# Pairs of chunks in four SwiGLU stages: one sum and two products moved from VectorE to GpSimd, with the sign taken by ScalarE's copies

### What is the reference?

```python
def _swiglu(x, wg, wu, wd):
    return (jax.nn.silu(x @ wg) * (x @ wu)) @ wd
...
    for l in range(DEPTH_2):
        g = norm_g[l]
        h = _swiglu(_rmsnorm(x, g[0]), ffn_w_gate[l, 0], ffn_w_up[l, 0], ffn_w_down[l, 0])
        x = x + 0.5 * _rmsnorm(h, g[1])
        h = _rmsnorm(x, g[2])
        ...mixer...
        x = x + _rmsnorm(h, g[3])
        h = _swiglu(_rmsnorm(x, g[4]), ffn_w_gate[l, 1], ffn_w_up[l, 1], ffn_w_down[l, 1])
        x = x + 0.5 * _rmsnorm(h, g[5])
```

### What was edited?

In each of the three pairs of the four stages, VectorE's `c_22` (sum for the second tokens) and both products of `pair_hidden` go to GpSimd, as `hidden(p)` in `add_blocks`. The sum there is announced by a semaphore of its own, `c_second`, and `c_ok` counts two steps per pair in place of three. The factor -1 of the products moves into three of ScalarE's copies from PSUM and into VectorE's `c_12`. The waits of the other engines are for the same data as before. The diff, with the repetitions for pairs 1 and 2 and the counts of `c_ok` in TensorE's program left out:

```diff
         c_ok = sem("c_ok")
+        c_second = sem("c_second")
...
-                def copy(o, bank, dst):
+                def copy(o, bank, dst, scale=1.0):
 
                     act.wait_ge(w_used, n + o + 1)
-                    act.activation(dst, ps[:, bank, :], ACT.Copy).then_inc(quad_out, 1)
+                    act.activation(dst, ps[:, bank, :], ACT.Copy, scale=scale).then_inc(quad_out, 1)
...
                 def silu_second(p, o, bank):
-                    act.wait_ge(c_ok, 3 * pair_no(s, p) + 2)
+                    act.wait_ge(c_second, pair_no(s, p) + 1)
                     act.wait_ge(w_used, n + o + 1)
...
-                copy(10, 1, s_5)
+                copy(10, 1, s_5, -1.0)
                 hi(13)
                 silu_first(0)
-                copy(11, 2, u_2)
+                copy(11, 2, u_2, -1.0)
                 hi(14, 15)
-                copy(13, 2, u_3)
+                copy(13, 2, u_3, -1.0)
...
-                def c_22(p):
-                    dve.wait_ge(quad_out, 6 * pair_no(s, p) + 5)
-                    dve.tensor_tensor(s_5, s_5, u_3, ALU.add).then_inc(c_ok, 1)
-
                 def c_12(p, o, bank):
                     dve.wait_ge(w_used, n + o + 1)
-                    dve.tensor_tensor(u_2, ps[:, bank, :], u_2, ALU.add).then_inc(c_ok, 1)
-
-                def pair_hidden(p, t):
-                    dve.wait_ge(quad_out, 6 * pair_no(s, p) + (6 if t else 3))
-                    dve.wait_ge(c_ok, 3 * pair_no(s, p) + (2 if t else 3))
-                    h, v = ((u_2, s_1), (s_5, u_3))[t]
-                    dve.scalar_tensor_tensor(h, h, -1.0, v, ALU.mult, ALU.mult).then_inc(quad_hid, 1)
+                    dve.scalar_tensor_tensor(u_2, ps[:, bank, :], -1.0, u_2, ALU.mult, ALU.add).then_inc(c_ok, 1)
...
                 lo(13, 14, 15)
-                c_22(0)
                 lo(16)
                 c_12(0, 14, 1)
-                pair_hidden(0, 0)
-                pair_hidden(0, 1)
                 lo(17)
...
             def add_blocks(s):
 
                 n = BASE[s]
+
+                def hidden(p):
+                    i = pair_no(s, p)
+                    pool.wait_ge(quad_out, 6 * i + 5)
+                    pool.tensor_tensor(s_5, s_5, u_3, ALU.add).then_inc(c_second, 1)
+                    pool.wait_ge(c_ok, 2 * i + 2)
+                    pool.tensor_tensor(u_2, u_2, s_1, ALU.mult).then_inc(quad_hid, 1)
+                    pool.wait_ge(quad_out, 6 * i + 6)
+                    pool.wait_ge(c_second, i + 1)
+                    pool.tensor_tensor(s_5, s_5, u_3, ALU.mult).then_inc(quad_hid, 1)
+
                 for p in (1, 2):
+                    hidden(p - 1)
                     pool.wait_ge(sum_ok, sum_count(s, p, Q_T1))
                     pool.wait_ge(quad_landed[1], 32 * (pair_no(s, p) + 1))
                     pool.dma_start(b_12, b_22, accum_op=ALU.add).then_inc(t3_landed, 16)
                 pool.wait_ge(sum_ok, sum_count(s, 2, Q_T2))
                 pool.wait_ge(raw_done, n + 29)
                 pool.dma_start(b_21, t_2, accum_op=ALU.add).then_inc(t4_landed, 16)
+                hidden(2)
```

More of the change, by code:

```diff
@@ L1055, in seven @@
                 pair(0, (8, 9, 10, 11, 13, 14, 15), 2, 3, 1, fill_first)
-                pe.wait_ge(c_ok, 3 * pair_no(s, 0) + 1)
+                pe.wait_ge(c_ok, 2 * pair_no(s, 0) + 1)
                 row_first(n + 16, (3, 0))
@@ L1086, in seven @@
                 pair(2, (28, 29, 31, 32, 34, 35, 36), 0, 2, 1, fill_third)
-                pe.wait_ge(c_ok, 3 * pair_no(s, 2) + 1)
+                pe.wait_ge(c_ok, 2 * pair_no(s, 2) + 1)
                 row_first(n + 37, (2, 3))
@@ L1786, in hi @@
                             split(n + o)
-                def copy(o, bank, dst):
+                def copy(o, bank, dst, scale=1.0):
                     act.wait_ge(w_used, n + o + 1)
-                    act.activation(dst, ps[:, bank, :], ACT.Copy).then_inc(quad_out, 1)
+                    act.activation(dst, ps[:, bank, :], ACT.Copy, scale=scale).then_inc(quad_out, 1)
                 def silu_first(p):
-                    act.wait_ge(c_ok, 3 * pair_no(s, p) + 1)
+                    act.wait_ge(c_ok, 2 * pair_no(s, p) + 1)
                     act.activation(s_1, s_1, ACT.Silu, scale=token_factor(s, 0)).then_inc(quad_out, 1)
                 def silu_second(p, o, bank):
-                    act.wait_ge(c_ok, 3 * pair_no(s, p) + 2)
+                    act.wait_ge(c_second, pair_no(s, p) + 1)
                     act.wait_ge(w_used, n + o + 1)
@@ L1835, in seven @@
                 hi(24)
-                copy(22, 0, s_5)
+                copy(22, 0, s_5, -1.0)
                 hi(25)
                 silu_first(1)
-                copy(23, 3, u_2)
+                copy(23, 3, u_2, -1.0)
                 hi(26, 27)
-                copy(25, 3, u_3)
+                copy(25, 3, u_3, -1.0)
                 hi(28, 29)
@@ L1849, in seven @@
                 turned(7, 3)
-                copy(31, 1, s_5)
+                copy(31, 1, s_5, -1.0)
                 hi(34)
                 silu_first(2)
-                copy(32, 0, u_2)
+                copy(32, 0, u_2, -1.0)
                 hi(35, 36)
-                copy(34, 0, u_3)
+                copy(34, 0, u_3, -1.0)
                 hi(37, 38)
@@ L2501, in seven @@
                 lo(25, 26, 27)
-                c_22(1)
                 lo(28)
                 c_12(1, 26, 0)
-                pair_hidden(1, 0)
-                pair_hidden(1, 1)
                 lo(29)
@@ L2516, in seven @@
                 lo(34, 35, 36)
-                c_22(2)
                 lo(37)
                 c_12(2, 35, 1)
-                pair_hidden(2, 0)
-                pair_hidden(2, 1)
                 lo(38)
```

### What did one profiled run look like?

The page is one execution under the profiler, slowest core; times in us unless marked ns, Lnnn a source line. Parts: engine busy times, 40 slices in busy tenths (PEclk is TensorE's granted clock), DMA queues, the critical chain, the costliest instruction groups (busy, mean ns, idle before and its releaser), DMA issues. The chain is left out here.

```text
span 1272.3 us, 17142 instructions
## 1 busy us (share of the span) xinstructions
PE 1254.9 (99%) x6759; PEld 1032.7 (81%) x6759; DVE 971.4 (76%) x989; ACT 743.1 (58%) x922; POOL 154.3 (12%) x132
## 2 busy tenths in 40 slices
PE   8999999999999999999999999999999999999998
PEld 7887788888778888877788887888888887788886
DVE  4487786554799896766898887897976687898895
ACT  4344555444756665756755676565667655755663
POOL 3000099000393000020000000000000200000000
PEclk9999999999999999999999999999999999999999
DMA  9997386556387665572668475865763544578562
GB/s 333 361 402 251 132 281 228 186 188 215 114 291 251 204 189 189 188 206 67 221 211 266 164 214 165 308 206 181 216 200 131 168 149 133 183 247 265 199 171 78
DMA packets 154299, 265.51 MB, mean 209 GB/s; under 512 B 9528, under 2 KB 94836, under 8 KB 152692
## 3 DMA queue, kind: packets, MB, share of 16 engines
q1 hardware_dynamic: 149504, 243.28, 55.9%
q0 software_dynamic: 4352, 21.06, 6.6%
q10 hardware_dynamic: 372, 0.19, 0.1%
HBM read 248.73 MB, written 1.05 MB: 196 GB/s over the span
## 5 line engine op out<-in xcount | busy, mean ns | idle before, releaser
L2172 DVE TENSOR_TENSOR w_lo<-raw,w_hi 128x2048 fp32r<-128x2048 f32 x147 | 340.9, 2324 | 71.7 <-ACT w_hi L1560 71.4
L1560 ACT ACTIVATE w_hi<-raw 128x2048 fp32r<-128x2048 f32 x147 | 280.1, 1910 | 66.2 <-PE ps L763 30.9
L761 PE MATMUL ps<-xT_pair,w_hi 128*128 128x256 f32 x368 | 108.3, 294 | 0.2 <-DVE xT_pair L2561 0.2
L762 PE MATMUL ps<-xT_pair,w_hi 128*128 128x256 f32 x368 | 104.8, 285 | 0.0
L763 PE MATMUL ps<-xT_pair,w_lo 128*128 128x256 f32 x368 | 104.7, 284 | 0.0
L939 PE MATMUL ps<-w_hi,xT_pair 128*128 128x512 f32 x256 | 101.2, 395 | 0.0
L940 PE MATMUL ps<-w_hi,xT_pair 128*128 128x512 f32 x256 | 99.8, 390 | 0.0
L2172 DVE TENSOR_TENSOR w_lo<-arena,w_hi 128x2048 fp32r<-128x2048 f32 x36 | 82.3, 2285 | 10.5 <-ACT w_hi L1756 10.5
L2998 POOL DMA_DIRECT2D arena<-arena x8 | 7.0, 870 | 632.7 <-DVE tmp L2417 632.7
L761 PEld LDWEIGHTS ps<-xT_pair,w_hi 128*128 128x128 f32 x368 | 71.0, 193 | 13.9 <-issue 12.3
L1756 ACT ACTIVATE w_hi<-arena 128x2048 fp32r<-128x2048 f32 x36 | 68.8, 1912 | 19.7 <-PE ps L999 12.9
(11 more groups left out here) (347 smaller groups left out, 2819.4 us busy)
## 6 DMA issues: line engine op xcount, KB each, us to landing
raw<-in_ffn_w_down SPq DMA_DIRECT2D x88, 512.0 KB, 4.5
arena<-in_ffn_w_up SPq DMA_DIRECT2D x48, 512.0 KB, 5.6
raw<-in_ffn_w_in SPq DMA_DIRECT2D x44, 512.0 KB, 4.6
raw<-in_ffn_w_gate SPq DMA_DIRECT2D x40, 512.0 KB, 3.9
raw<-in_ffn_w_up SPq DMA_DIRECT2D x40, 512.0 KB, 5.0
raw<-in_conv_w_in SPq DMA_DIRECT2D x24, 512.0 KB, 9.4
arena<-in_ffn_w_gate SPq DMA_DIRECT2D x24, 512.0 KB, 4.6
rows<-in_ffn_w_gate SPq DMA_DIRECT2D x24, 512.0 KB, 6.2
```

Of the source, the lines that this page charges most:

```text
L761: pe.matmul(o, a_hi, b_lo, start=first, stop=False, skip_group_check=True)
L762: pe.matmul(o, a_hi, b_hi, start=False, stop=False, skip_group_check=True)
L1560: act.activation(w_hi[:, slot_of(n), :], raw[:, raw_slot(n), :], ACT.Copy).then_inc(hi_ready, 1)
L2172: dve.tensor_tensor(w_lo[:, slot_of(n), :], source(n), w_hi[:, slot_of(n), :].bitcast(F32), ALU.subtract).then_inc(raw_done, 1)
```

### What were the times without the change?

| what | value |
|---|---|
| median of three runs | 1273.91 us |
| the profiled execution: its time, its span | 1274.0 us, 1272.3 us |
| TensorE (PE) busy | 1254.9 us, 99% of the span |
| VectorE (DVE) busy | 971.4 us, 76% |
| ScalarE (ACT) busy | 743.1 us, 58% |
| GpSimd (POOL) busy | 154.3 us, 12% |
| granted TensorE clock, mean | 0.998 of full speed |

### Faster or slower?

Change in run time: +1.4%.

The kernel with the change took 1290.41 us (median of four runs, 1289.45 to 1293.94) beside 1273.22 us for the kernel before on the same chips. The ratio is 1.0139, with a 95% interval from 1.0123 to 1.0155: it is 17 us slower.

What follows compares the result with a forecast made beforehand. TensorE, busy for 99% of the span at a granted clock of 0.998, was taken to set the time. The terms summed to 0 on its path, at most a microsecond back: 1273.6 us, between 1272.0 and 1275.8.

Steps and rivals of the forecast that it cites:

- TensorE sets the time and VectorE's work is off the path: Four stages: TensorE, busy 99% of the span, waits for VectorE once, 1.2 us; moving about 25 us gives back little more.
- 1.20 to 1.45 us for a GpSimd product of 512 columns: End of pair 0: estimated from 2.39 and 2.90 us for 1024 columns; second product ends 1.9 us before the transposes.
- The rival: GpSimd and VectorE hinder each other on SBUF: 2.9 us a product, 8 us in all, 1282 us; chance of slower 0.14.
- Pair 1 has more work in between: Between pair 1's products and their transposes: more work than at pairs 0 and 2, so only those two could be late.
- `c_12` ends 0.5 us sooner: End of pair 0: without the sum VectorE's low part starts about 0.6 us sooner, so `c_12` ends near 402.5.

### Why was the prediction wrong?

The prediction was 1273.6 us, no change, within 1272.0 to 1275.8; the kernel took 1290.41 us. The main cause is that GpSimd's second product ends 1.3 to 2.6 us too late in two of three pairs, because GpSimd and VectorE shut each other out for the length of an instruction: TensorE waits for the second product eight times, 14.5 us in all. With the products on GpSimd but VectorE made to wait for them, every product took 1.29 us and the kernel 1278.2 us; with VectorE's neighbouring instructions cut into four pieces each, a product took 1.7 us and the kernel 1276.9 us; with the products back on VectorE and all else of the change kept it took 1272.6 us.

**That TensorE sets the time and VectorE's work is off the path: right.** The change took three operations of 0.68 us per pair from VectorE, and no time came back for it. With the sum alone on GpSimd the time was that of before (ratio 0.9997, 0.9987 to 1.0007). What the prediction left out is the other direction: held back, VectorE can get onto the path. With VectorE made to wait for the products, TensorE waited four times 0.7 us for a low part.

**The step that failed: 1.20 to 1.45 us for a GpSimd product of 512 columns, so that two of them end before the transposes.** With VectorE held back it is 1.29 us, so the estimate from the longer instructions was fair for GpSimd alone. Beside VectorE it was up to 3.3 us. GpSimd's products stand exactly where VectorE goes back to its low parts, subtractions of 2.28 us with two inputs in SBUF, and a product that meets one waits for its end and then takes its own 1.15 us. From the end of `c_12`, VectorE's sum that the first product waits for and the second follows, two of 1.29 us would take 2.6 us; the second ended 6.6 us behind it at pair 0, 4.6 at pairs 1 and 2.

The trace of before already showed it, first of all in the very group that the estimate was taken from, eight multiplications of one shape, 128x1024 (min/median/max ns):

```profile
L2934 POOL TENSOR_TENSOR arena<-arena x8: 2398/2899/3797, 163.9 to 218.7; 128x1024 f32<-128x1024 f32 x8
```

Its mean of 2.90 us was no price of an instruction but a mixture: 2.40 us when undisturbed, up to 3.80 when not. The same holds for GpSimd's mask instructions, of one shape, 128x128:

```profile
L2986 POOL TENSOR_SCALAR_AFFINE_SELECT arena<-arena x8: 292/2150/2153, 344.7 to 389.5; 128x128 f32<-128x128 f32 x8
```

and in the timelines of GpSimd and VectorE of the kernel before, in FFN1:

```profile
381.87 2.15 POOL L2986 TENSOR_SCALAR_AFFINE_SELECT arena<-arena 128x128 f32<-128x128 f32 x1
```

```profile
381.39 2.48 DVE L2172 TENSOR_TENSOR w_lo<-tmp,w_hi 128x2048 fp32r<-128x2048 f32 x1
```

The same instruction took 292 ns or 2150 ns. The slow one starts 0.5 us into a low part, which ends at 383.87, and ends itself at 384.02. One that took 292 ns started inside a VectorE instruction that reads one input from PSUM and one from SBUF, and neither of the two was held up:

```profile
350.54 0.29 POOL L2986 TENSOR_SCALAR_AFFINE_SELECT arena<-arena 128x128 f32<-128x128 f32 x1
```

```profile
350.06 0.68 DVE L2387 TENSOR_TENSOR hT_lo<-ps,hT_hi 128x512 fp32r<-128x512 f32 x1
```

I took GpSimd's cost from two group means and didn't ask for the spread of one form, which was the one question that mattered.

The Trainium skill states the rule, in "SBUF — State Buffer", section "Who interferes with whom": a VectorE instruction with two SBUF inputs contends with a GpSimd instruction that reads SBUF, and the one that comes second is blocked until the other is done, not slowed. This case's traces agree: 2.28 us became 3.38, and 1.29 became 3.3, by waits for the other's end; pieces of a quarter of the length cut the product to 1.67 us.

**The rival: named, and its size was too small.** I gave the two engines hindering each other on SBUF, with 2.9 us a product, as the way to slower, and 0.14 for it, at 1282 us: 1.0 us behind pairs 0 and 2 of each stage, 8 us. The products took up to 3.3 us, and the waits were 6.5 us behind pair 0, 8.0 behind pair 1 and none behind pair 2. The rival had the right mechanism and a wrong place for it, which is the next point.

**"Pair 1 has more work in between", so only pairs 0 and 2 can be late: wrong.** The eight waits are behind pairs 0 and 1; pair 2 has none. In the program the first transposes of pair 1 come after a single block product of the next pair; the second block product and the down product, which I counted as work in between, stand behind them. The timelines of VectorE and TensorE's weight loads before, at pair 1 of FFN1, show the slack:

```profile
450.76 0.69 DVE L2453 SCALAR_TENSOR_TENSOR rows<-rows 128x512 f32<-128x512 f32 x1
```

```profile
452.28 0.14 PEld L964 LDWEIGHTS ps<-ident,arena 128*128 128x128 f32 x1
```

The product ended at 451.45, and 0.8 us later the transposes needed it. Pair 0 had 2.87 us. So even two undisturbed GpSimd products are slightly late at pair 1: `c_12` ended at 449.87 there, two of 1.29 us end at 452.45, and the load stood at 452.28. With VectorE held back the loads of these transposes waited 0.5 us for the product in each stage, against 2.4 us with the change alone. The rest is the exclusion's. After the change the waits at FFN1 were 2.55 us behind pair 0 and 1.97 us behind pair 1:

```profile
457.44 0.33 PE L965 MATMUL ps<-ident,arena 128*128 128x128 f32 x1 [1.97 <-POOL rows L2986]
```

Pair 2 escapes because VectorE has only one low part to do behind it: its first product takes 3.27 us and its second 1.28, and TensorE has as much work in front of the transposes as after pair 0. It escapes narrowly: the second product ended 4.6 us behind `c_12`, and the transposes' turn came 4.9 us behind it.

**That `c_12` ends 0.5 us sooner with the sum gone from VectorE: wrong too.** The sum on GpSimd meets a low part as well. At FFN1's pair 0 it held up the one in front of `c_12`:

```profile
395.95 3.29 POOL L2981 TENSOR_TENSOR rows<-rows 128x512 f32<-128x512 f32 x1 [5.55 <-ACT rows L1792]
```

```profile
398.00 3.39 DVE L2173 TENSOR_TENSOR w_lo<-raw,w_hi 128x2048 fp32r<-128x2048 f32 x1
```

```profile
408.66 0.14 PEld L965 LDWEIGHTS ps<-ident,arena 128*128 128x128 f32 x1 [2.98 <-POOL rows L2986]
```

The transposes' turn was at 408.66 - 2.98 = 405.68, 3.69 us behind the end of `c_12` at 401.99. In the kernel before `c_12` ended at 403.03 and the transposes' load stood at 407.30, 4.27 us behind it. So about 0.6 us of the longest wait is the sum's; with the products on VectorE the slack there hides it.

**The rest of the 16.9 us.** 14.5 are the waits. 1.7 are matmuls at the lower clock (by the granted clock below): the windows of the kernel after (start:end, length, busy us and count of PE, PEld, DVE, ACT and POOL, then granted clock, DMA share and GB/s) show it twice in the four stages, once behind the longest wait and once behind one of 1.97 us:

```profile
408.00:412.00 4.00, 3.33 (x12) 2.72 (x13) 2.01 (x2) 0.72 (x2) 1.51 (x2) 0.68 0.69 171
412.00:416.00 4.00, 4.00 (x17) 3.24 (x16) 4.00 (x3) 0.48 (x1) 0.00 (x0) 0.89 0.99 193
...
1225.00:1229.00 4.00, 4.00 (x14) 3.23 (x14) 2.74 (x2) 0.60 (x1) 0.00 (x0) 0.57 0.00 0
```

By these means each costs 1.7 us (4 x 0.32 + 4 x 0.11, and 4 x 0.43), together 3.4, an estimate. The kernel before has none there, but one at 25 to 50 us (clock 0.93, 1.75 us) that the profiled execution of the kernel after didn't have, so the net is 1.7 us. The remaining 0.7 us of idle time weren't traced to a cause; a single new wait of 0.7 us for a load of `in_ada_w` near the start, far from the change, is as large.

**What stays open.** No run separates whether the exclusion is by the order of issue alone. At FFN1's pair 0 VectorE issued its next instruction while GpSimd's waited, and the two then took turns. The 5.4 us that stay with VectorE held back are accounted for only in part: 2.8 us of waits for the low part, and the late transposes of pair 1.

### What carries over to other kernels?

Before work goes to GpSimd beside a VectorE that is busy with two-input SBUF instructions, price it as its own time plus what is left of VectorE's running instruction, for each GpSimd instruction of the chain, and add GpSimd's time to VectorE's; here 1.29 us became 3.3. Look at the minimum and the maximum of one form on GpSimd, not at the mean. And read the slack at every place where the result is needed: here the pair that looked safest had 0.8 us, while the sum, which nobody needed soon, could move alone without a cost, and without a gain.

### What did the runs show of the hardware that I had not expected?

The record of an instruction on either engine includes the time in which the other engine shut it out (GpSimd's product from 402.07 to 405.34 beside a low part that ended at 404.19), so busy time on GpSimd and VectorE overstates the work: 24.8 us of VectorE's time moved, and GpSimd's busy time rose by 88.5 us. With VectorE held back in that place the 24 products together took 31 us of GpSimd's time, with the overlap 62.7 us.

TensorE's granted clock fell to the lower of its two levels (1.2 of 2.4 GHz) in two of the eight places, behind waits of 2.55 and 1.97 us; of the four waits of about 2 us at pair 1 one had it behind it, of those of 1.3 us none.
